# A norm gain folded into weight units, and squares moved from GpSimd to ScalarE and VectorE

**Profile.** How to read it: one execution, slowest core, us unless ns; L and a number is a source line. 1 busy time by engine, 2 the same in 40 slices (tenths; PEclk the granted TensorE clock), 3 DMA queues, 4 the chain that set the end, 5 groups by cost and what they waited for, 6 DMA issues and landing times.

```text
span 965.8 us, 13236 instructions; the slowest of 8 cores (962.9 to 965.8 us)
## 1 busy us (share of the span) xinstructions
PE 943.8 (98%) x5385; PEld 905.2 (94%) x5385; DVE 567.3 (59%) x782; ACT 474.2 (49%) x682; POOL 33.8 (3%) x22
## 2 busy tenths in 40 slices
PE   7999999999999999999999999999999999898997
PEld 7999999999999999999999999999999998566886
DVE  4885454555555555445577655553333458778885
ACT  5865452444424443334455455443223336767874
POOL 0000000000000000000000000000000000226200
PEclk8999999999999999999999999999999999999999
DMA  8433433244332343324450354434445476179994
GB/s 273 164 108 111 131 88 109 66 113 130 107 109 66 108 127 117 92 62 173 140 165 24 110 152 140 131 126 139 122 129 154 138 214 231 51 230 294 324 337 152
DMA packets 38220, 138.98 MB, mean 144 GB/s; under 512 B 4752, under 2 KB 4880, under 8 KB 37904
## 3 DMA queue, kind: packets, MB, share of 16 engines
q1 hardware_dynamic: 37872, 137.59, 45.8%
q10 hardware_dynamic: 288, 0.54, 0.2%
HBM read 137.59 MB, written 0.52 MB: 143 GB/s over the span
## 4 chain that ended last, share of the span: by engine, by line
PE 90%; ACT 3%; DVE 2%; POOL 2%; issue 1%; DMA 1%; SPq 0%; DVEq 0%; ACTq 0%; POOLq 0%
PE bank L691 29%; PE bank L693 29%; PE bank L692 29%; POOL ff_sq L685 1%; DMA y<-in_x_win 1%; PE bank L791 1%; ACT w_more_hi L1153 1%; PE bank L1044 1%; PE bank L1115 0%; PE bank L1011 0%; ACT s_t L1307 0%; DVE w_more_lo L1438 0%; ACT w_cut_hi L1153 0%; POOL ff_sq L675 0%; PE bank L997 0%
## 5 line engine op out<-in xcount | busy, mean ns | idle before, releaser
L1438 DVE TENSOR_TENSOR w_cut_lo<-w_raw,w_cut_hi 128x1024 fp32r<-128x1024 f32 (+1 forms) x155 | 188.7, 1219 | 163.0 <-ACT w_cut_hi L1153 156.2
L1153 ACT ACTIVATE w_cut_hi<-w_raw 128x1024 fp32r<-128x1024 f32 x151 | 158.4, 1052 | 111.1 <-PE bank L693 108.4
L691 PE MATMUL bank<-h_win_hi,w_cut_hi 128*128 128x384 f32 x256 | 88.0, 344 | 3.1 <-DVE h_win_lo L1439 3.1
L693 PE MATMUL bank<-h_win_hi,w_cut_lo 128*128 128x384 f32 x256 | 87.2, 340 | 0.0
L692 PE MATMUL bank<-h_win_lo,w_cut_hi 128*128 128x384 f32 x256 | 87.1, 340 | 0.0
L691 PE MATMUL bank<-aT_hi,w_cut_hi 128*128 128x384 f32 x256 | 86.3, 337 | 0.1
L692 PE MATMUL bank<-aT_lo,w_cut_hi 128*128 128x384 f32 x256 | 86.0, 336 | 0.0
L693 PE MATMUL bank<-aT_hi,w_cut_lo 128*128 128x384 f32 x256 | 86.0, 336 | 0.0
L692 PE MATMUL bank<-ffT_lo,w_cut_hi 128*128 128x384 f32 x192 | 64.5, 336 | 0.0
L691 PE MATMUL bank<-ffT_hi,w_cut_hi 128*128 128x384 f32 x192 | 64.5, 336 | 0.0
L693 PE MATMUL bank<-ffT_hi,w_cut_lo 128*128 128x384 f32 x192 | 64.5, 336 | 0.0
(11 more groups left out here) (263 smaller groups left out, 2317.2 us busy)
## 6 DMA issues: line engine op xcount, KB each, us to landing
w_raw<-in_w_units SPq DMA_DIRECT2D x163, 512.0 KB, 3.7
w_late<-in_w_units SPq DMA_DIRECT2D x49, 512.0 KB, 10.8
w_raw<-in_x_units SPq DMA_DIRECT2D x32, 512.0 KB, 3.6
x_rest_in<-in_x_rest SPq DMA_DIRECT2D x4, 640.0 KB, 14.6
y<-in_x_win SPq DMA_DIRECT2D x4, 384.0 KB, 9.6
dist<-in_dist SPq DMA_DIRECT2D x1, 1536.0 KB, 20.2
x_res<-in_x_win SPq DMA_DIRECT2D x1, 1536.0 KB, 8.7
x_gain<-in_q_scale SPq DMA_DIRECT2D x1, 512.0 KB, 11.0
```

What stands on the lines that cost most here:

```text
L691: pe.matmul(dst, stat[0], mov[0], start=first, stop=False)
L693: return pe.matmul(dst, stat[1], mov[0], start=False, stop=last)
L1153: act.activation(unit(u)[0], raw(u), ACT.Copy).then_inc(unit_hi, 1)
L1438: return dve.tensor_tensor(dst, src, hi.bitcast(f32), ALU.subtract)
```

**Old kernel.**

| | before |
|---|---|
| time, median of three runs | 994.79 us |
| the profiled execution's own time | 967.65 us |
| its span on the slowest core (core 2) | 965.8 us |
| TensorE busy | 943.8 us, 98% |
| VectorE, ScalarE busy | 567.3 us, 474.2 us |
| GpSimd busy | 33.8 us, 22 instructions |
| granted clock, die 0 and die 1 | 0.995, 0.995 |
| HBM read | 137.59 MB, 143 GB/s over the span |

**Task.**

```python
x = x + rms_norm(h, g_post_mix[1])          # h: the attention's output projection
h = squared_relu_mlp(rms_norm(x, g_pre_mlp[1]), w_up[1], w_down[1])
x = x + rms_norm(h, g_post_mlp[1])

def rms_norm(x, g):    return x * rsqrt(mean(x * x, -1) + EPS) * g
def squared_relu_mlp(h, w_up, w_down):
    a = relu(h @ w_up)                      # (128 x 1024) @ (1024 x 4096) on each core
    return (a * a) @ w_down                 # (128 x 4096) @ (4096 x 1024)
```

**Modification.** The gain `g_pre_mlp` of layer 1 becomes a sixth column of `gains`, by the rows of `w_up`, and the cuts of the `UP1` units multiply by it: ScalarE as the scale of its copy, VectorE in one operation with the subtraction. `normed` then writes the residual `x_tok` itself, which `HT` turns; `x_gain`, `gain_pre` and its load fall away, and so do ScalarE's copies to `ff_sq` and all of GpSimd's work but the constants. The squares of the first halves go to ScalarE, those of the second halves to VectorE. Two cuts (`AO` 7, `UP1` 0 0) are placed earlier.

```diff
-          ("AO", 7): (("PV", AG - 1), True), **{("UP1", 0, c): (("PV", AG - 1), True) for c in range(3)},
+          ("AO", 7): (("PT", 3, 2), True), ("UP1", 0, 0): (("PT", 3, 2), True),
+          ("UP1", 0, 1): (("PV", AG - 1), True), ("UP1", 0, 2): (("PV", AG - 1), True),
...
         # block.gpsimd
-            pool.tensor_tensor(x_gain[:, :], x_tok[:, :], gain_pre[:, :], ALU.mult).then_inc(gains_mixed, 1)
-            pool.tensor_tensor(gain_pre[:, :], gain_pre[:, :], gain_post[:, :], ALU.mult).then_inc(gains_mixed, 1)
...
-            for half in range(2):
-                cols = part(half, HALF)
-                read_out(pool, JOB["AO", half])
-                pool.tensor_tensor(ff_sq[:, half, :], ff_sq[:, half, :], gain_post[:, cols], ALU.mult) \
-                    .then_inc(y_gained, 1)
-                pool.wait_ge(y_gained, half + 1)
-                pool.tensor_tensor(x_tok[:, cols], x_tok[:, cols], ff_sq[:, half, :], ALU.add).then_inc(x1_ready, 1)
...
-                pool.tensor_tensor(ff_sq[:, i % 2, :], ff_r[:, i % 2, :], ff_r[:, i % 2, :], ALU.mult) \
-                    .then_inc(sq1_ready, 1)
...
         # block.tensor, turn_x
-                    mm = pe.transpose(bank(n)[:, part(i)], x_gain[:, part(4 * half + i)], ident[:, :])
+                    mm = pe.transpose(bank(n)[:, part(i)], x_tok[:, part(4 * half + i)], ident[:, :])
...
         # block.scalar
-                act.activation(unit(u)[0], raw(u), ACT.Copy).then_inc(unit_hi, 1)
+                scale = gains[:, GAINS - 1, UNITS[u][2]:UNITS[u][2] + 1] if UNITS[u][0] == "UP1" else 1.0
+                act.activation(unit(u)[0], raw(u), ACT.Copy, scale=scale).then_inc(unit_hi, 1)
...
-                if half:
-                    act.wait_ge(y_read, 2)
-                    for i in range(2):
-                        m = JOB["AO", i]
-                        act.activation(ff_sq[:, i, :], bank(m)[:, :], ACT.Copy, scale=inv_tok).then_inc(evacuated[BANK_OF[m]], 1)
...
+            def square_hidden(q):
+                if q:
+                    job_ended(act, JOB["T1", q - 1, 0])
+                read_out(act, JOB["UP1", q, 0])
+                act.activation(ff_sq[:, 0, :], ff_r[:, 0, :], ACT.Square).then_inc(sq1_ready[0], 1)
...
         # block.scalar, hidden1 and turn_hidden
+                if i == 1:
+                    square_hidden(0)
...
+                if half and q < 3:
+                    square_hidden(q + 1)
...
         # block.vector
-                minus(lo, raw(u), hi).then_inc(unit_cut, 1)
+                gain = gains[:, GAINS - 1, UNITS[u][2]:UNITS[u][2] + 1] if UNITS[u][0] == "UP1" else None
+                minus(lo, raw(u), hi, gain).then_inc(unit_cut, 1)
...
-                    normed(n, 1, gain_pre, x_gain, h1_ready)
+                    normed(n, 1, x1_ready)
...
+            def square_hidden(q):
+                read_out(dve, JOB["UP1", q, 1])
+                if q:
+                    job_ended(dve, JOB["T1", q - 1, 1])
+                dve.tensor_tensor(ff_sq[:, 1, :], ff_r[:, 1, :], ff_r[:, 1, :], ALU.mult).then_inc(sq1_ready[1], 1)
+
+            def hidden1(n, q, half):
+                if q == 0 and half:
+                    square_hidden(0)
...
         # block.vector, turn_hidden
+                if half and q < 3:
+                    square_hidden(q + 1)
```

More of the change, by code:

```diff
@@ L46 @@
 WARM_TOKENS = 12
-GAINS = 5
+GAINS = 6
 FIRST = 2
@@ L314, in __call__, with build @@
         self.eng.wait_ge(self.sem, self.n)
-def build(nc, w_units, x_units, x_win, x_rest, dist_in, a_dist_in, q_scale_in, gains_in, post_mix1, pre_mlp1, post_mlp1,
+def build(nc, w_units, x_units, x_win, x_rest, dist_in, a_dist_in, q_scale_in, gains_in, post_mix1, post_mlp1,
           decay_fwd, decay_bwd, sinks, out):
@@ L403, in build @@
     gain_post = sb("gain_post", [P, D], f32)
-    gain_pre = sb("gain_pre", [P, D], f32)
-    x_gain = sb("x_gain", [P, D], f32)
+    q_scale = sb("q_scale", [P, D], f32)
     attn0 = at[0]
@@ L413, in build @@
     a_dist = sb("a_dist", [P, WIN], f32)
-    q_scale = x_gain
     more0 = (nc.sbuf_usable_end - 8 * UNIT) // 32 * 32
@@ L461, in build @@
     at_hi, x1_ready = sem("at_hi"), sem("x1_ready")
-    gains_mixed, h1_ready = sem("gains_mixed"), sem("h1_ready")
-    y_read, y_gained = sem("y_read"), sem("y_gained")
+    y_read = sem("y_read")
     sum_ready, total_ready, token_sd, token_inv = sem("sum_ready"), sem("total_ready"), sem("token_sd"), sem("token_inv")
-    sq1_ready = sem("sq1_ready")
+    sq1_ready = [sem(f"sq1_ready{i}") for i in range(2)]
     out_ready, stored = sem("out_ready"), sem("stored")
@@ L645, in _ @@
                         sp.dma_start(dst, src).then_inc(attn_params, 16)
-                    for dst, src in ((gain_post[:, :], post_mix1), (gain_pre[:, :], pre_mlp1)):
-                        sp.dma_start(dst, src.partition_broadcast(P)).then_inc(late_params, 16)
+                    sp.dma_start(gain_post[:, :], post_mix1.partition_broadcast(P)).then_inc(late_params, 16)
             for half in range(2):
@@ L661, in _ @@
             pool.wait_ge(consts, CONSTS)
-            pool.wait_ge(late_params, 32)
-            for half in range(2):
-                read_out(pool, JOB["AQ", half])
-                read_out(pool, JOB["XT", half])
-            pool.wait_ge(p_ready, AH)
-            pool.tensor_tensor(x_gain[:, :], x_tok[:, :], gain_pre[:, :], ALU.mult).then_inc(gains_mixed, 1)
-            pool.wait_ge(gains_mixed, 1)
-            pool.tensor_tensor(gain_pre[:, :], gain_pre[:, :], gain_post[:, :], ALU.mult).then_inc(gains_mixed, 1)
-            for half in range(2):
-                cols = part(half, HALF)
-                read_out(pool, JOB["AO", half])
-                pool.tensor_tensor(ff_sq[:, half, :], ff_sq[:, half, :], gain_post[:, cols], ALU.mult) \
-                    .then_inc(y_gained, 1)
-                pool.wait_ge(y_gained, half + 1)
-                pool.tensor_tensor(x_tok[:, cols], x_tok[:, cols], ff_sq[:, half, :], ALU.add).then_inc(x1_ready, 1)
[L680 to L684, removed]
-                pool.tensor_tensor(ff_sq[:, i % 2, :], ff_r[:, i % 2, :], ff_r[:, i % 2, :], ALU.mult) \
-                    .then_inc(sq1_ready, 1)
         @block.tensor
@@ L1077, in turn_x @@
                 keep_warm(n, 0 if half else WARM_TOKENS)
-                pe.wait_ge(h1_ready, half + 1)
+                pe.wait_ge(x1_ready, half + 1)
                 for i in range(4):
-                    mm = pe.transpose(bank(n)[:, part(i)], x_gain[:, part(4 * half + i)], ident[:, :])
+                    mm = pe.transpose(bank(n)[:, part(i)], x_tok[:, part(4 * half + i)], ident[:, :])
                 mm.then_inc(job_done, 1)
@@ L1112, in turn_hidden @@
                 i = 2 * q + half
-                pe.wait_ge(sq1_ready, i + 1)
+                pe.wait_ge(sq1_ready[half], q + 1)
                 for b in range(4):
@@ L1363, in hidden1 @@
                 if i >= 2:
-                    act.wait_ge(sq1_ready, i - 1)
+                    act.wait_ge(sq1_ready[half], q)
                 act.activation(ff_r[:, i % 2, :], bank(n)[:, :], ACT.Relu, scale=inv_x) \
                    .then_inc(evacuated[BANK_OF[n]], 1)
+                if i == 1:
+                    square_hidden(0)
                 if i == 3:
@@ L1705, in attn_out, with normed @@
                     .then_inc(evacuated[BANK_OF[n]], 1)
-            def normed(n, use, gain, dst, ready):
+            def normed(n, use, ready):
                 for half in range(2):
@@ L1712, in normed @@
                         dve.tensor_tensor(total, sums[:, 0:1], sums[:, 1:2], ALU.add).then_inc(total_ready, 1)
-                    dve.tensor_tensor(z_tok[:, half, :], bank(n + half)[:, :], gain[:, part(half, HALF)], ALU.mult) \
-                        .then_inc(y_read, 1)
+                    ins = dve.tensor_tensor(z_tok[:, half, :], bank(n + half)[:, :], gain_post[:, part(half, HALF)], ALU.mult)
+                    ins.then_inc(evacuated[BANK_OF[n + half]] if use == 1 else y_read, 1)
                 dve.wait_ge(token_sd, 2 * use - 1)
@@ L1717, in normed @@
                 dve.wait_ge(token_inv, 2 * use - 1)
-                dve.wait_ge(y_read, 2 * use)
+                if use == 2:
+                    dve.wait_ge(y_read, 2)
                 for half in range(2):
-                    x = dst[:, part(half, HALF)]
+                    if use == 1:
+                        read_out(dve, n + half)
+                    x = x_tok[:, part(half, HALF)]
                     dve.scalar_tensor_tensor(out=x, in0=z_tok[:, half, :], scalar=inv_tok, in1=x, op0=ALU.mult,
@@ L1725, in attn_project @@
                 if half == 0:
-                    dve.wait_ge(gains_mixed, 2)
-                    normed(n, 1, gain_pre, x_gain, h1_ready)
+                    dve.wait_ge(late_params, 16)
+                    for i in range(2):
+                        read_out(dve, JOB["XT", i])
+                    normed(n, 1, x1_ready)
```

(12 more changed lines are left out.)

**Estimate beforehand.** In the last 115 us, layer 1's MLP, TensorE was taken as bound by loading and cutting weight units. Savings of 4.5 + 1.7 = 6.2 us, some 6 expected to arrive, gave 989 us, range 962 to 993.

**Outcome.** New time over old: 0.9872, so faster.

The changed kernel took 972.8 us in the median of four runs (962.9 to 983.53), against 985.5 us for the kernel before in the same session (975.34 to 995.03, four runs). The ratio is 0.9872, 95% interval 0.9829 to 0.9914: 1.3% faster. In the two slower runs of the changed kernel two cores stood at a clock of 0.96 to 0.97, so the ratio compares fast runs alone, 963.63 and 962.9 us against 975.34 and 976.22 us, 12.5 us less. Forecast had been 989 us, some 6 us less than 994.79. The time lies in the stated range and within 2%.

The account below looks back on a forecast made before the run.

Parts of the forecast that it names:

- Leaving GpSimd out: Layer 1's MLP, before the first turned tiles: squares on ScalarE and VectorE remove about 3.5 + 1.05 = 4.5 us.
- The gain on 32 cuts: Cuts of layer 1's up units: multiplying by the gain costs next to nothing, since no instruction is added.
- the sum: Layer 1's MLP: 4.5 us at the first turned tiles plus 1.7 in the first up quarter, 6.2 us saved.
- Three waits for cuts in the first quarter: First quarter of the up units: TensorE's three waits for slowed VectorE cuts, 0.58 us in the one shown, save 1.7 us.
- Not all was to arrive: Near the end, transfers already busy at 336 GB/s may limit the 6.2 us gain; some 6 us expected.
- The side forecast: Four quarters: squares queued with the cuts delay them some 2.5 us each, 10 against 6 gained, 999 us; slower, chance 0.03.

**Why the prediction was right in its direction and half the size.**

Main cause: GpSimd and VectorE got in each other's way in layer 1's MLP, and the change ends that. It takes 8.4 us off that stage, from the first transposes of the residual to the end of the last matmul (102.8 to 94.4 us, median of eight cores), and 3.8 us are given back ahead of it, where a table that grew by 32 bytes moved other tiles. The traces thus show less than 5 us; the other 8 or so of the 12.5 us between the timed runs are likely a lower clock of the kernel before, as told below, which is not shown. On a chip where both were traced, giving VectorE's cuts of the up weights the three-operand form of the gain, and nothing else, took the stage from 104.27 to 100.47 us, and the whole change to 98.42: 3.8 of 5.85 us come with the form of one instruction. (A cut is VectorE's making of the remainder of a weight unit.)

**Leaving GpSimd out was to remove the wait ahead of the first turned tiles and the low clock behind it, 4.5 us.** The wait went, and 5.6 us with it: 3.6 us from start to start of the matmuls around it (3.49 printed as idle), and 2.0 us at the lower of the clock's two levels, 0.50, where 1.05 had been counted from the eight transposes alone; the matmuls behind them had been slow too. But leaving GpSimd out was not needed for it. With all eight squares put back on GpSimd in the changed kernel the stage took 98.80 us, against 98.83 without, on a chip where the clock fell to 0.81 in parts of it. Moving the squares alone, with the cuts left in their old form, removes the wait too (the stage then took 100.96 us on that chip); the two parts do the same work twice.

**The gain on 32 cuts was to cost next to nothing, since no instruction is added.** This is the step that failed as a mechanism, though the size of the sum does not hang on it. No instruction is added, but each changes its form, from TENSOR_TENSOR (two operands) to SCALAR_TENSOR_TENSOR (three). A stream of the first kept GpSimd's first square going for 11 to 12 us, through nine or ten unslowed cuts; a stream of the second let it in at once, in 1.30 us with nothing else changed, and the cuts beside it took 2.06 us instead of 1.27. The form's own price is small: three cuts in a row take 3.67 us instead of 3.48.

The Trainium skill states (SBUF — State Buffer, "Who interferes with whom") that a VectorE instruction with two inputs in SBUF contends with a GpSimd instruction that reads SBUF, under an exclusive lock. The trace of the kernel before agrees in the first quarter of the up projection, where cuts of 1.21 us and GpSimd's operations of 1.29 us take turns at 2.15 to 2.31 us each:

```profile
861.96 2.27 DVE L1438 TENSOR_TENSOR w_cut_lo<-w_late,w_cut_hi 128x1024 fp32r<-128x1024 f32 x1 [1.41 <-ACT w_cut_hi L1153]
...
863.10 2.28 POOL L675 TENSOR_TENSOR ff_sq<-ff_sq,gain_post 128x512 f32<-128x512 f32 x1
```

Both forms have two inputs in SBUF, so by that rule alone they would behave alike; the measurement decides that they do not where GpSimd comes to a stream of cuts under way. The form alone does not decide it either: the cuts in the rows above are two-operand ones and still take turns, with GpSimd at work before VectorE's first cut there.

**Three waits for cuts in the first quarter of the up projection were to go, 1.7 us.** That TensorE waits for slowed cuts was right, the size too small: 6.54 us went up to the first turn, of which 3.6 are the wait there, so 2.9 us for the first quarter. The 0.58 us that the profile prints as idle starts at the modelled end of a matmul of 0.39 us, whose successor would have started after 0.23. From start to start the three waits took 1.01, 0.96 and 0.97 us, 0.73 to 0.78 too long each, and the matmul behind each 0.33 to 0.34 us. The prediction's 1.70 us of a slowed cut is a mean of two at 2.31 and two at 1.21, and its 1.03 us of an undisturbed one is a window's busy time divided by all cuts that touch the window: an undisturbed cut took 1.21. Neither enters the sum. That contention by GpSimd is one part of it was shown by giving it work that nobody reads in the changed kernel: three cuts of 2.06 us instead of 1.27, and 0.7 us more for the stage. What ScalarE's two copies and the two cuts placed earlier are worth stays open.

**Not all was to arrive, as the transfers near the end might not keep up.** They did not hold it back: 344 GB/s instead of 309 in the window of the former wait, and the last part of the stage within 0.3 us of before.

**What the sum left out.** A sixth column of gains takes 32 bytes, and every tile behind it moves. With those 32 bytes alone added to the kernel before, a stretch of layer 0's MLP took 217.71 instead of 216.67 us on all eight cores, the kernel 1.0054 [1.0034, 1.0073] of the time before. Undone in the changed kernel, the stretch took 216.67 us again, and the stage began at 855.8 us on that chip, against 859.0 in the changed kernel on the first.

**The time against the trace.** The profiled spans differ by 4.0 us, the timed runs by 12.5. In one trace of the kernel before with shifted tiles, six of eight cores fell to a clock of 0.81 some way behind the wait for GpSimd's squares and took 111 us for the stage, two did not and took 102 to 104. The mean clock of those six, 0.979 to 0.983, is also that of most cores of the kernel before on the same chip, in runs of 975 to 976 us, while the changed kernel with its tiles put back, and without the wait, ran there at 0.995 or more on nearly all. That the timed runs of before on the first chip lost time in this way is likely, since they took 975 to 976 us too; their clock was not recorded, so it is not shown, and neither is it that the wait brings the clock down: one core with the same wait came back to 1.00. On two further chips the clock fell to 0.81 in parts of the stage in the changed kernel as well, and the change was worth 0.9993 and 0.9973.

**Luck.** The 989 us were counted from 994.79 us, where other runs of the same kernel took 975 to 976, and only a range down to 962 took in the 972.8 measured. The sum missed 2.2 us of the stage's gain and the 3.8 us given back ahead of it, and said nothing of the clock in the timed runs.

The side forecast, slower through squares in the cutting queues (999 us), did not come: TensorE waits for no square any more, and its weight loads for cuts twice, 0.5 us each, behind 848 us.

**What to carry to other kernels.**

An operand added to an instruction changes its form, and forms of nearly equal cost (3.48 and 3.67 us for three cuts here) can treat another engine differently: look at what GpSimd does beside a VectorE stream before moving its work. When a change resizes an early tile, compare a stretch that it does not touch, matmul by matmul; if that moved, put the tiles back first. Cost a wait on pipelined matmuls from start to start, and add what the lower clock takes behind it.

**What the runs showed of the hardware that was not expected.**

- GpSimd's 128 x 512 square took 1.03 us undisturbed, 1.1 to 2.0 us beside a stream of three-operand cuts, and 11.2 to 12.3 us where it came to a stream of two-operand ones under way. Why the forms differ is open.
- 32 bytes of placement cost 3.2 to 4.5 us in 727 (matmul 250 to 4500, medians of eight cores). In the stretch looked at, about 140 of 1,250 matmuls came 4 to 7 ns late, all with weights in one pair of tiles. Why that pair is open.
- Behind one wait of 3.6 us cores were granted 0.50 for 3.4 to 6.8 us and then 1.00; some 5 to 6 us later six of them fell to 0.81 for 72 to 77 us, nearly to the end of the kernel, and one stayed at 1.00. In the first trace of the kernel before all eight cores had a wait of 3.5 us and 0.50 behind it, and all then stayed at 1.00 up to the last matmuls.
